# A row-tile stage of a hybrid encoder layer, re-staged: one step per hop, halo rows of four slots normed together

**Profile.** How to read it: one execution, slowest core, us unless ns; L and a number is a source line. 1 busy time by engine, 2 the same in 40 slices (tenths; PEclk the granted TensorE clock), 3 DMA queues, 4 the chain that set the end, 5 groups by cost and what they waited for, 6 DMA issues and landing times. The chain is left out here.

```text
span 3227.5 us, 67064 instructions; the slowest of 8 cores (3211.8 to 3227.5 us)
## 1 busy us (share of the span) xinstructions
PE 2533.7 (79%) x24912; PEld 1503.2 (47%) x24912; DVE 1789.1 (55%) x2191; ACT 1890.4 (59%) x2835; POOL 841.6 (26%) x1369
## 2 busy tenths in 40 slices
PE   3798893666565568888988888888887598999999
PEld 2454442445444313333333434444444495666666
DVE  0266673332233179999999999989888211111100
ACT  3555554444444467888988878888886223233332
POOL 0388885221112232211010110110110132222222
PEclk9899996788877778999999999999998658999999
DMA  6755531000010012222232333333344581111110
GB/s 211 214 164 164 152 112 54 25 27 27 27 40 19 24 47 71 85 85 98 94 110 95 123 111 133 128 121 134 136 138 153 198 289 47 43 41 34 48 36 21
DMA packets 94846, 313.03 MB, mean 97 GB/s; under 512 B 11328, under 2 KB 23616, under 8 KB 91328
## 3 DMA queue, kind: packets, MB, share of 16 engines
q1 hardware_dynamic: 90368, 300.36, 27.2%
q0 software_dynamic: 4160, 8.39, 1.8%
HBM read 283.41 MB, written 33.69 MB: 98 GB/s over the span
## 5 line engine op out<-in xcount | busy, mean ns | idle before, releaser
L1285 DVE TENSOR_SCALAR_CACHE_REDUCE junk<-score,thr 128x512 uint8<-128x512 f32 (+15 forms) x194 | 912.6, 4704 | 28.7 <-POOL thr L1214 4.3
L1186 ACT ACTIVATE E<-pp 128x1024 bf16<-128x1024 f32 x544 | 557.5, 1026 | 217.1 <-PE pp L1103 203.8
L1184 ACT ACTIVATE E<-pp 128x1024 bf16<-128x1024 f32 x544 | 544.9, 1030 | 17.2 <-PE pp L1087 16.7
L1121 PE MATMUL pp<-E,dgw 128*128 128x512 bf16 x1088 | 342.9, 398 | 3.9 <-POOL dgw L1203 3.9
L1096 PE MATMUL pp<-qT,KT 64*128 64x128 bf16 x2176 | 216.9, 221 | 133.9 <-ACT E L1186 61.9
L1133 PEld LDWEIGHTS pp<-V,E 128*128 128x128 bf16 x4352 | 194.8, 99 | 153.8 <-issue 76.0
L1096 PEld LDWEIGHTS pp<-qT,KT 64*128 64x128 bf16 x2176 | 130.6, 95 | 283.8 <-issue 276.6
L535 PE MATMUL pp<-Wp,xT 128*128 128x512 bf16 (+1 forms) x1536 | 247.9, 318 | 18.5 <-DVE kf L404 18.5
L1539 PE MATMUL pp<-x1T,W 128*128 128x128 bf16 x4096 | 235.4, 220 | 27.1 <-ACT rr L1577 27.1
L1086 PE MATMUL pp<-IKT,iqT 64*128 64x512 bf16 x544 | 212.9, 392 | 53.9 <-ACT E L1184 25.2
L1222 POOL TENSOR_SCALAR sst<-sst 128x2 f32<-128x2 f32 x15 | 11.5, 769 | 912.5 <-ACT sjunk L1164 912.5
(11 more groups left out here) (241 smaller groups left out, 4185.8 us busy)
## 6 DMA issues: line engine op xcount, KB each, us to landing
V<-V_scr SPq DMA_DIRECT2D x136, 520.0 KB, 4.5
KT<-KT_scr SPq DMA_DIRECT2D x136, 512.0 KB, 3.6
xt<-xb SPq DMA_DIRECT2D x64, 512.0 KB, 4.6
stg<-w_ff SPq DMA_DIRECT2D x32, 1024.0 KB, 6.8
xt<-xo SPq DMA_DIRECT2D x32, 512.0 KB, 3.9
stw<-w_in SPq DMA_DIRECT2D x8, 1572.0 KB, 7.4
V_scr<-Vg SPq DMA_DIRECT2D x16, 520.0 KB, 3.2
wa<-w_ada SPq DMA_DIRECT2D x2, 4096.0 KB, 28.2
```

The costliest lines, as they stand in the source:

```text
L1121: last = pe.matmul(PB[sb_], lhsT=dgw[n % 2][:, h, :], rhs=E[t % NE][:, e * 512:(e + 1) * 512], start=(h == 0), stop=(h == 7))
L1184: act.activation(out=E[t % NE][:], in_=TP[t % 2][:], func=AF.Relu).then_inc(a_ev, 1)
L1186: act.activation(out=E[t % NE][:], in_=TP[t % 2][:], func=AF.Exp, scale=0.125).then_inc(a_ev, 1)
L1285: dve.tensor_scalar(out=junk8[:, 0:nk], in0=sc[:, 0:nk], scalar1=t[:, k:k + 1], scalar2=0.0, op0=OP.is_ge, op1=OP.add, accum_out=ct[:, k:k ...
```

**Old kernel.**

| what | value |
|---|---|
| time, median of 3 runs | 3283.64 us (3243.11 to 3318.65) |
| profiled execution | 3229.04 us, span of its slowest core 3227.5 us |
| busy share of the span | PE 79%, ACT 59%, DVE 55%, POOL 26% |
| own-tile stage, from the trace | about 505 to 1120 us |
| granted TensorE clock, mean of the span | 0.904 to 0.907 on the eight cores |

**Reference program.**

```python
h = rms_norm(x, g_norm1) * (1.0 + sc1) + sh1                 # x: (2, 8192, 1024)
u = h @ w_in                                                 # 3144 columns
q, k, v, iq, ik, iw, ca, cg = jnp.split(u, split_pts, axis=-1)
q = partial_rope(rms_norm(q.reshape(B, S, 8, 64), g_q), cos, sin)   # 16 of 64 dims turn
k = partial_rope(rms_norm(k.reshape(B, S, 8, 64), g_k), cos, sin)
iq = partial_rope(iq.reshape(B, S, 8, 64), cos, sin)
ik = partial_rope(ik.reshape(B, S, 1, 64), cos, sin)[:, :, 0, :]
attn = dsa_sparse_attention(q, k, v, iq, ik, iw * 8 ** -0.5)        # indexer, top 256, softmax
# conformer_conv(ca, cg):
g = ca * sigmoid(cg)
y = depthwise_causal_conv(g, w_dw, taps=31) + b_dw                  # needs 30 rows before the tile
conv = silu(layer_norm(y, g_conv_ln, b_conv_ln))
mixed = concat([rms_norm(attn, g_out_attn), rms_norm(conv, g_out_conv)], axis=-1)
x = x + gt1 * (mixed @ w_out)
# then the squared-ReLU MLP with its own adaLN modulation
```

**Modification.**

- The loop runs over 20 tiles: 16 slots, and before each four slots one tile with the 4 x 32 halo rows of those slots. A halo tile is normed and transposed like any other, and GpSimd copies 32 of its columns beside each slot's 128.
- Each hop from one engine to the next has a step of its own (K_SQ to K_CTR), so the loop has NOT + K_END = 38 steps, and a slot passes through 17 of them. Most tiles become rings of two to four. All four channel groups of the taps share one PSUM bank.
- The inverse roots are an add and a power of -0.5 on GpSimd. SiLU is a Sigmoid on ScalarE and a multiply on VectorE; Sqrt and Silu are gone from the stage.
- q and iq sit in one tile of 16 heads: they are rotated together on GpSimd (16 of 64 columns) and turned into bf16 by four operations of VectorE, and copied by one of ScalarE after the transposes.
- The diagonal tap matrices are made by four large multiplies (three on VectorE, one on GpSimd) in place of 124 small operations.
- `w_in` is scaled into two tiles, `Wkv` and `Wow`, by five ScalarE operations per chunk in place of one.

The core of the diff follows. Of the new loops it has only a part of the lines; the removed loops are those printed above.

```diff
                 for kc in range(8):
-                    w_sp.wait_ge(s_wp, kc - 1)
+                    w_sp.wait_ge(s_wp, 5 * (kc - 1))
                     w_sp.wait_ge(s_wrow, 6 * (kc - 1))
...
                 for kc in range(8):
                     w_act.wait_ge(s_stw[kc % 2], 16 * (kc // 2 + 1))
                     w_act.wait_ge(s_mod, 5)
-                    act.activation(out=Wp[:, kc, :], in_=stw[kc % 2][:], func=AF.Copy, scale=gmod[:, 0, kc:kc + 1]).then_inc(s_wp, 1)
+                    for w, to, c0, cn in ((Wkv, WK, CK, 1024), (Wkv, WIK, CIK, 64), (Wow, WQ, CQ, 512), (Wow, WIQ, CIQ, 512), (Wow, WIW, CIW, 1032)):
+                        act.activation(out=w[:, kc, to:to + cn], in_=stw[kc % 2][:, c0:c0 + cn], func=AF.Copy, scale=gmod[:, 0, kc:kc + 1]).then_inc(s_wp, 1)
...
+        NOT = NSLOT + NSLOT // 4
+        TO = lambda n: n + n // 4 + 1
+        slot_at = {TO(n): n for n in range(NSLOT)}
+        K_SQ, K_RS, K_XH, K_XTR, K_XT, K_PRJ, K_CP, K_TAP, K_YT, K_QB = 1, 2, 3, 4, 5, 6, 7, 8, 9, 10
+        K_YTR, K_BN, K_QTR, K_LN, K_AFF, K_SIG, K_SIL, K_CVB, K_CTR, K_END = 10, 11, 11, 12, 13, 14, 15, 16, 17, 18
+
+        def own_at(s, lag):
+            return slot_at.get(s - lag)
...
+            for s in range(NOT + K_END + 1):
+                if s < NOT:
+                    w_sp.wait_ge(o_xh, s - NXO + 1)
+                    if s in slot_at:
+                        n = slot_at[s]
+                        sp.dma_start(out=oxt[s % NXO][:], in_=xo[n * 128:(n + 1) * 128, :]).then_inc(o_x[s % NXO], 16)
+                    else:
+                        h = s // 5
+                        sp.dma_start(out=oxt[s % NXO][:], in_=xhal[h * 128:(h + 1) * 128, :]).then_inc(o_x[s % NXO], 16)
...
+            for s in range(NOT + K_END):
+                n = own_at(s, K_QTR)
+                if n is not None:
+                    w_act.wait_ge(o_trq, n + 1)
+                    w_act.wait_ge(o_qst[n % 2], 32 * (n // 2))
+                    act.activation(out=qT[n % 2][:], in_=PBh[7].rearrange("p (k t) -> p k t", k=8), func=AF.Copy).then_inc(o_qT, 1)
+                i = s - K_XH
+                if 0 <= i < NOT:
+                    c = i % 8
+                    w_act.wait_ge(o_rs, 2 * i + 2)
+                    w_act.wait_ge(o_tr, i - 1)
+                    act.activation(out=oxh[i % 2][:], in_=oxt[i % NXO][:], func=AF.Copy, scale=orst[:, c:c + 1]).then_inc(o_xh, 1)
+                n = own_at(s, K_YT)
...
+                    w_act.wait_ge(o_rs, 2 * (i - 7))
+                    act.activation(out=ojunk[:], in_=oxt[i % NXO][:], func=AF.Square, accum_out=ossq[:, i % 8:i % 8 + 1]).then_inc(o_ssq, 1)
+                n = own_at(s, K_SIG)
+                if n is not None:
+                    w_act.wait_ge(o_aff, 2 * n + 2)
+                    w_act.wait_ge(o_sil, n - 1)
+                    act.activation(out=ysg[n % 2][:], in_=yn[n % 4][:], func=AF.Sigmoid).then_inc(o_ysg, 1)
+                n = own_at(s, K_CVB)
+                if n is not None:
+                    w_act.wait_ge(o_crs, 2 * n + 2)
+                    w_act.wait_ge(o_ctr, n - 1)
+                    act.activation(out=cvb[n % 2][:], in_=yn[n % 4][:], func=AF.Copy, scale=stD[n % 2][:, 1:2]).then_inc(o_cvb, 1)
+                n = own_at(s, K_PRJ)
+                if n is not None:
                     for cc in range(4):
                         w_act.wait_ge(o_ci, 4 * n + cc + 1)
                         w_act.wait_ge(o_u, 4 * n + cc - 1)
                         act.activation(out=sg[cc % 2][:], in_=PB[4 + cc % 2][:, 160:320], func=AF.Sigmoid, bias=bias_cc[:, 4 + cc:5 + cc]).then_inc(o_sg, 1)
...
+                n = own_at(s, K_SIL)
+                if n is not None:
+                    w_act.wait_ge(o_sil, n + 1)
+                    w_act.wait_ge(o_csq, n)
+                    w_act.wait_ge(o_cvb, n - 1)
+                    act.activation(out=junkD[:], in_=yn[n % 4][:], func=AF.Square, accum_out=stD[n % 2][:, 0:1]).then_inc(o_csq, 1)
+                n = own_at(s, K_CTR)
+                if n is not None:
                     w_act.wait_ge(o_ctr, n + 1)
...
+                    w_act.wait_ge(o_mst[n % 2], 16 * (n // 2))
+                    act.activation(out=mixc[n % 2][:], in_=PBh[3][:, 0:512].rearrange("p (k t) -> p k t", k=4), func=AF.Copy).then_inc(o_mixc, 1)
...
+        def dve_taps(cc):
+            w_dve.wait_ge(o_const, 64)
+            dve.tensor_tensor(out=dgc[:, cc, :, :], in0=ident_b[:].unsqueeze(1).to_broadcast([128, 31, 128]),
+                              in1=wdw_sb[:, cc, :].unsqueeze(2).to_broadcast([128, 31, 128]), op=OP.mult).then_inc(o_dgc[0], 1)
 
...
+                if s in (2, 4, 6):
+                    dve_taps((s - 2) // 2)
...
+                    dve.tensor_tensor(out=q[:, 0:8, 16:64], in0=q[:, 0:8, 16:64], in1=rs[:, 0:8, :].to_broadcast([128, 8, 48]), op=OP.mult).then_inc(o_qb, 1)
+                    dve.tensor_copy(b[:, 8:16, 16:64], q[:, 8:16, 16:64]).then_inc(o_qb, 1)
+                    dve.tensor_tensor(out=b[:, :, 0:16], in0=qro[n % 3][:], in1=rs.to_broadcast([128, 16, 16]), op=OP.mult).then_inc(o_qb, 1)
+                    w_dve.wait_ge(o_qb, 4 * n + 1)
+                    dve.tensor_tensor(out=b[:, 0:8, 16:64], in0=q[:, 0:8, 16:64], in1=gq_row[:, 16:64].unsqueeze(1).to_broadcast([128, 8, 48]), op=OP.mult).then_inc(o_qb, 1)
...
+                n = own_at(s, K_SIL)
+                if n is not None:
+                    w_dve.wait_ge(o_ysg, n + 1)
+                    dve.tensor_tensor(out=yn[n % 4][:], in0=yn[n % 4][:], in1=ysg[n % 2][:], op=OP.mult).then_inc(o_sil, 1)
...
+            for s in range(NOT + K_END):
+                if s == 2:
+                    pool.tensor_tensor(out=dgc[:, 3, :, :], in0=ident_b[:].unsqueeze(1).to_broadcast([128, 31, 128]),
+                                       in1=wdw_sb[:, 3, :].unsqueeze(2).to_broadcast([128, 31, 128]), op=OP.mult).then_inc(o_dgc[1], 1)
+                i = s - K_RS
+                if 0 <= i < NOT:
+                    c = i % 8
+                    w_pool.wait_ge(o_ssq, i + 1)
+                    w_pool.wait_ge(o_xh, i - 7)
+                    pool.tensor_scalar(out=orst[:, c:c + 1], in0=ossq[:, c:c + 1], scalar1=1.0 / D, scalar2=EPS, op0=OP.mult, op1=OP.add).then_inc(o_rs, 1)
+                    w_pool.wait_ge(o_rs, 2 * i + 1)
+                    pool.tensor_tensor(out=orst[:, c:c + 1], in0=orst[:, c:c + 1], in1=omh[:, 0:1], op=OP.pow).then_inc(o_rs, 1)
...
+                    w_pool.wait_ge(o_xT, 5 * h + 1)
+                    w_pool.wait_ge(o_ci, 4 * (n - 1))
+                    pool.tensor_copy(oxT[n % 2][:, :, 0:32], xTh[h % 2][:, :, n % 4, :]).then_inc(o_hal, 1)
...
+                n = own_at(s, K_SIL)
+                if n is not None:
...
+                    w_pool.wait_ge(o_csq, n + 1)
...
+                    pool.tensor_tensor(out=t[:, 1:2], in0=t[:, 1:2], in1=omh[:, 0:1], op=OP.pow).then_inc(o_crs, 1)
+                n = own_at(s, K_TAP)
+                if n is not None:
...
+                    w_pool.wait_ge(o_qf, 2 * n + 2)
...
+                    pool.tensor_tensor(out=qr[:], in0=qf[n % NQF][:, :, 0:16], in1=g16[:], op=OP.mult).then_inc(o_ro, 1)
...
+                    pool.tensor_tensor(out=qro[n % 3][:], in0=qt1[:], in1=qt2[:], op=OP.add).then_inc(o_ro, 1)
+                n = own_at(s, K_AFF)
+                if n is not None:
+                    w_pool.wait_ge(o_ln, n + 1)
+                    pool.tensor_tensor(out=yn[n % 4][:], in0=yn[n % 4][:], in1=gln_sb[:], op=OP.mult).then_inc(o_aff, 1)
+                    w_pool.wait_ge(o_aff, 2 * n + 1)
+                    pool.tensor_tensor(out=yn[n % 4][:], in0=yn[n % 4][:], in1=bln_sb[:], op=OP.add).then_inc(o_aff, 1)
...
+        def own_pe():
+            for s in range(NOT + K_END):
+                n = own_at(s, K_YTR)
...
+                    w_pe.wait_ge(o_yT, 4 * n + 4)
+                    w_pe.wait_ge(o_y, n)
+                    w_pe.wait_ge(o_mixc, sum(TO(m) < TO(n) - (K_CTR - K_YTR) for m in range(NSLOT)))
...
+                        last = pe.transpose(PB[3][:, cc * 128:(cc + 1) * 128], yT[n % 2][:, cc, :], ident_f[:])
...
+                i = s - K_XTR
+                if 0 <= i < NOT:
+                    w_pe.wait_ge(o_xh, i + 1)
+                    w_pe.wait_ge(o_xT, i)
...
+                        last = pe.transpose(PBh[0][:, kc * 128:(kc + 1) * 128], oxh[i % 2][:, kc * 128:(kc + 1) * 128], ident_b[:])
...
+                n = own_at(s, K_QTR)
...
+                    w_pe.wait_ge(o_qb, 4 * n + 4)
+                    w_pe.wait_ge(o_qT, n)
...
+                        last = pe.transpose(PBh[7][:, pr * 128:(pr + 1) * 128], q2[:, pr * 128:(pr + 1) * 128], ident_b[:])
...
+                n = own_at(s, K_PRJ)
...
+                    w_pe.wait_ge(o_xT, TO(n) + 1)
+                    for o, c0 in ((1, WQ), (2, WIQ)):
+                        w_pe.wait_ge(o_qf, 2 * (n - 1) + o)
...
```

(193 more changed lines are left out.)

376 lines of the change are left out of this document (100 added, 276 removed).

**Estimate beforehand.** No engine is full; dependencies inside one step bound the own-tile stage. TensorE 281 us, waits 80, filling 35 and draining 25 make about 420 instead of 615; the cast returns 5. From 3255: 3065 us, 8 in 10 between 3005 and 3125.

**Outcome.** The kernel now needs 6.4% less time.

The changed kernel takes 0.9359 of the time before (95% interval 0.9322 to 0.9396). Its median is 3078.76 us (3027.3 to 3174.47, 4 runs) against 3263.38 us; both medians hold runs in which the cores of a die were granted a lower clock, and the ratio rests on the undisturbed ones. The profiled execution spans 3025.7 us, against 3227.5 us, so 201.8 us are gone.

What follows compares the result with a forecast made beforehand.

Steps and rivals of the forecast that it cites:

- the chain inside a step: Own-tile stage: projection, norm, rotation, gate, taps and conv norm hang on one another, so a slot repeats every 36.2 us.
- the normed halo rows: Own-tile stage: TensorE stands 90 us waiting for them; with a step per hop this should all but vanish.
- the query chain: Own-tile stage: TensorE stands 88 us for this chain on VectorE; with a step per hop this should all but vanish.
- TensorE's work: Own-tile stage: TensorE sets the step; its work at full clock is 281 us, or 17.5 us a slot.
- Waits: Own-tile steps: two PSUM banks in the gate, transposes behind VectorE's copies; 4 us for some 20 steps, 80 us.
- Filling: Start of the own-tile stage: filling the thin steps was estimated at 35 us.
- Draining: End of the own-tile stage: draining the thin steps was estimated at 25 us.
- The weight cast in five pieces: Scaling of the weights: the cast in five pieces was estimated to give back 5 us of the gain.
- The base of 3255 us: Whole kernel before the change: time assumed from three runs between 3243 and 3319 us, the profiled one at 3229.
- GpSimd: Own-tile steps: estimated at 12 to 13 us a step, below TensorE; eight roots at once cost about 1.7 us.
- The rival: In-order engines make a ring across two steps; each of 38 steps lasts 17 us, stage 646 us, kernel about 3290 us.
- The table loads: ScalarE in the own-tile stage: loads of 1.28 us, three in a slot, go.

**Why the prediction was right.**

**The main cause is that each hop between engines has a step of its own.** With the changed kernel's rings, powers, halo tiles and tap matrices all kept, and only the hops merged from 17 steps of a slot to 7, the own-tile stage took 586.3 us, against 418.0 us with a step per hop and 613.9 us before; the kernel took 0.9903 of the time before and not 0.9359. So the step per hop is worth 168 us of the stage's 196 us when it alone is taken away. The other way round, the kernel before without table loads, roots and halo work on ScalarE saves 42 us (571.6 us). The merged kernel keeps the program order that was made for separate hops; one with its orders tuned anew was not tried, and might lose less. The step per hop without the rings, and the joint query tile, the large tap multiplies and the shared PSUM bank by themselves, were not tried either.

**What bounded the stage.** The prediction said that the chain inside a step bounds it and no engine does, and that the waits for the normed halo rows (90.3 us) and for the query chain (88.5 us) would all but vanish. In the steps they did: TensorE's wait for the query chain is 2.1 us in all, and none for halo rows comes back. One part of the reading was wrong: 30.6 of the 90.3 us were the first wait of the stage, before any tile was normed, and the changed kernel still waits 28.9 us there. Cutting ScalarE's busy time in the stage from 269.0 to 192.2 us, with the order of work of the kernel before, shortened it by 19.9 us only, so the engine's load was not the limit.

**The sum, 420 us forecast and 418.0 us measured, term by term.**

- TensorE's work, taken as busy time times granted clock, 355 x 0.79 = 281 us, or 17.5 us a slot: in a full step at a granted clock of 1.00 it was 16.9 us. From the first projection to the last taps TensorE was busy for 287 us, in the whole stage for 299.5 us; the clock came to 0.94 there and not to 1.00.
- Waits, taken as 4 us in each of 20 steps, 80 us: 54 us (341.3 less 287.1), of them 37 us for VectorE's copies ahead of the transposes. The prediction had named this wait. With VectorE copying the transposed tile ahead of the two query copies, the stage took 397.0 us in place of 417.8 us (means of the cores), which shows what held TensorE there.
- Filling, 35 us: 34.3 us up to the first projection (68 us up to the first taps, of which the rest is in the two terms above). About 12 us of it is ScalarE waiting for the first root on GpSimd, which stood behind a tap matrix of 10.93 us and, as shown further down, behind VectorE's.
- Draining, 25 us: 42.4 us, the term that was put too low. The last steps hold little work for TensorE but each still waits for ScalarE and VectorE, with single waits up to 7.9 us.
- The weight cast in five pieces, 5 us: ScalarE was busy with it for 30.0 us and not 23.2 us, but the own-tile stage began no later (503.3 us in place of 503.6 us, means of the cores), so this term was too large.

The waits came 26 us under and the draining 17 us over, and clock and busy time 6 us over in the long part. That the total came within 3 us is luck: the errors of the terms cancelled. The forecast ratio is 0.942 (3065 of 3255 us), the measured one 0.9359; the 5 us for the cast did not show, and the stages behind, for which nothing was put, took 6 us less in the mean of the cores. The base of 3255 us was 8 us below the median that was measured beside the changed kernel.

**GpSimd** was put at 12 to 13 us a step and below TensorE. It was busy for 189.5 us in the stage, 11.8 us a slot, and the eight-root power took 1.67 us, as in the kernel before. No wait of TensorE in the stage ended on GpSimd; ScalarE waited 12 us for it in the filling and 17.5 us in six waits later on.

**The rival**, that the in-order engines make all 38 steps equally long and the stage 646 us, did not show: full steps take 20 to 23 us, one without taps 14.6 us (641.31 to 655.88 us) and one without projections 9.5 us (700.23 to 709.71 us).

**The table loads** were called a gain without a price. Their worth depends on the order of work: in the changed kernel, 40 loads (51 us of ScalarE) put back cost the stage 31.7 us (29.7 us in the mean of the cores); in the kernel before, taking 48 of them out with all roots and adding powers on GpSimd gave 19.9 us. The Trainium skill, "ScalarE: Activation LUTs", section "What ACT_TABLE_LOAD costs", states 1283 ns and a drain of about 1380 ns for every switch. The 1283 ns stand in the traces of this case; the drain does not: with the loads put back, a load began at 739.85 us, 0.02 us after the activation ahead of it had ended, and the next activation at 741.14 us.

**What to carry to other kernels.**

Where no engine is full and the chain of waits runs through four in-order engines, give every hop its own step, with the rings that it needs, before work is removed: here rings and removed work without the separate steps gave 28 us of 196 us (586.3 us in place of 613.9 us), and the work removed in the order of the kernel before about a fifth of the gain. Forecast such a stage as the busiest engine's work, plus the waits that its place in the others' program order leaves, plus filling and draining, and take the drain from the longest waits between engines, not from the mean. In the new schedule look for the engine that has its own late work ahead of what the bounding engine needs first: moving one copy ahead of two others gave another 21 us.

**What the runs showed of the hardware that was not expected.**

**VectorE and GpSimd hold each other up, but only in some pairs.** In the kernel with the hops merged, VectorE's scaling of the query and its cast to bf16, while GpSimd does the affine part of the conv norm:

```profile
797.31 1.46 DVE L778 TENSOR_TENSOR qf<-qf,qrs 128x384 f32<-128x384 f32 x1 [0.92 <-POOL qro L873]
798.69 1.41 DVE L779 CAST q16b<-qf 128x384 bf16<-128x384 f32 x1
800.03 0.41 DVE L780 TENSOR_TENSOR q16b<-qro,qrs 128x256 bf16<-128x256 f32 x1
```

```profile
797.09 1.26 POOL L877 TENSOR_TENSOR yn<-yn,gln_sb 128x512 f32<-128x512 f32 x1
798.50 1.39 POOL L879 TENSOR_TENSOR yn<-yn,bln_sb 128x512 f32<-128x512 f32 x1
```

The same two operations in the changed kernel, in a step in which GpSimd stood idle:

```profile
700.60 0.55 DVE L778 TENSOR_TENSOR qf<-qf,qrs 128x384 f32<-128x384 f32 x1
701.06 0.35 DVE L779 CAST q16b<-qf 128x384 bf16<-128x384 f32 x1
```

The multiply takes 1.46 us for 0.55 us, the cast 1.41 us for 0.35 us, and each ends 0.2 to 0.4 us after the GpSimd operation beside it (798.77 and 798.35 us; 800.10 and 799.89 us). Other pairs run side by side: the batch statistics of VectorE took 0.68 us beside a GpSimd multiply (changed kernel, at 763.20 us) and 0.68 us beside an idle GpSimd (kernel before, at 852.28 us).

The dearest case lies in the filling of the changed kernel, where VectorE makes two tap matrices and GpSimd one:

```profile
514.65 15.11 DVE L726 TENSOR_TENSOR dgc<-ident_b,wdw_sb 128x3968 bf16<-128x3968 bf16 x2 [7.13 <-DMA bln_sb<-bln]
514.70 10.93 POOL L820 TENSOR_TENSOR dgc<-ident_b,wdw_sb 128x3968 bf16<-128x3968 bf16 x1 [7.39 <-DMA bln_sb<-bln]
525.71 4.11 POOL L827 TENSOR_SCALAR orst<-ossq 128x1 f32<-128x1 f32 x1
```

VectorE needs 4.28 us for such a matrix where nothing holds it up, so the two took 15.11 us for 8.6 us. The one-column operation that follows on GpSimd, 0.19 us elsewhere, took 4.11 us and ended with VectorE's second matrix (529.82 and 529.76 us). It is the first root's, and ScalarE had waited 12.24 us when it could norm the first tile.

The kernel before had its two query multiplies (1.58 and 1.51 us in the mean; a multiply of this size takes 0.68 us in the changed kernel) beside GpSimd's affine part in the slot looked at, on the chain for which TensorE waited. By these figures I estimate 1.7 us a slot, 27 us of that stage; no run takes it out by itself. The Trainium skill, "GPSIMD Engine Reference", section "Specifications", states that the SBUF interfaces are shared with VectorE, with contention where a VectorE instruction runs in a 2-port mode or has two SBUF inputs. The multiplies have two SBUF inputs, and these rows agree; the cast has one, and no row shows in which mode it ran.

**With gaps went a lower clock, so they cost more than their own time.** Granted clocks over the stage were 0.77 with the hops merged, 0.79 before, 0.87 with a step per hop and 0.89 with the copies swapped, for almost the same matmuls: 337.7, 355.2, 299.5 and 288.6 us of TensorE. The sixteen 512-column projections of a slot took 3.62 us in a full step of the changed kernel, at a granted clock of 1.00, and 5.62 us in the merged kernel, behind a gap of 7.54 us, after which the clock was 0.66 (829 to 835 us) and before that 0.50, the lower of the two levels, 1.2 GHz (819 to 829 us).
